# Expert groups of a mixture-of-experts stage written out one by one, with the combine summed in PSUM and the last down matrices cut into column halves

**Profiler page.** One profiled execution on the slowest core, in us unless ns is written; L12 is line 12 of the kernel. 1 busy time (PEld: TensorE's weight loads), 2 busy tenths in 40 slices (PEclk: granted clock), 3 DMA queues, 4 the chain that ended last, 5 costly groups with the idle time before them and its releaser, 6 DMA issues.

```text
span 847.0 us, 14631 instructions
## 1 busy us (share of the span) xinstructions
PE 732.3 (86%) x5989; PEld 549.3 (65%) x5989; DVE 386.7 (46%) x851; ACT 176.3 (21%) x238; POOL 121.1 (14%) x84
## 2 busy tenths in 40 slices
PE   8866997978998999898799868689989989998985
PEld 6856887874766575566587656467947665755662
DVE  4495769566122112212229999964561221222122
ACT  4541333541011101100211111253210111011012
POOL 5462451140000000000002253500000000000000
PEclk9987999979999999999999989889999999999998
DMA  9986232507999999999993221214279999999992
GB/s 290 253 242 264 101 150 100 194 6 320 420 423 421 421 421 422 421 423 422 356 371 128 73 77 51 87 48 154 87 311 421 422 422 421 422 422 422 421 422 106
DMA packets 68158, 240.54 MB, mean 284 GB/s; under 512 B 15484, under 2 KB 40088, under 8 KB 43544
## 3 DMA queue, kind: packets, MB, share of 16 engines
q1 hardware_dynamic: 66968, 237.92, 72.1%
q10 hardware_dynamic: 1152, 2.11, 0.7%
HBM read 238.96 MB, written 1.05 MB: 283 GB/s over the span
## 4 chain that ended last, share of the span: by engine, by line
PE 44%; DVE 25%; DMA 23%; issue 5%; ACT 2%; SPq 1%; POOL 0%; DVEq 0%; POOLq 0%; ACTq 0%
DMA ring<-in_moe_w_down_dram 23%; PE pair L1478 7%; PE pair L1491 7%; PE bank L1513 7%; PE bank L1367 4%; PE pair L1568 3%; PE pair L1435 3%; PE bank L1435 2%; PE bank L1524 2%; DVE XN L1285 2%; PE pair L1395 2%; PE pair L1524 2%; DVE arena L1292 1%; DVE XN L1263 1%; SPq L391 1%
## 5 line engine op out<-in xcount | busy, mean ns | idle before, releaser
L1478 PE MATMUL pair<-arena,XN 128*128 128x128 f32 x512 | 126.1, 419 | 25.8 <-DVE arena L956 25.8
L1478 PEld LDWEIGHTS pair<-arena,XN 128*128 128x128 f32 x512 | 123.1, 335 | 37.6 <-DVE arena L956 37.6
L1491 PE MATMUL pair<-ring,arena 128*32 128x256 f32 x2048 | 117.2, 381 | 0.0
L1491 PEld LDWEIGHTS pair<-ring,arena 128*32 128x32 f32 x2048 | 63.4, 110 | 42.9 <-issue 2.7
L989 DVE TENSOR_TENSOR H<-H,bank 128x512 f32<-128x512 f32 x32 | 22.0, 688 | 133.3 <-PE pair L1524 133.3
L1367 PE MATMUL bank<-ones 128*128 128x128 f32 x580 | 72.6, 286 | 4.4 <-issue 3.3
L1367 PEld LDWEIGHTS bank<-ones 128*128 128x128 f32 x580 | 70.6, 202 | 5.1 <-issue 3.9
L487 POOL TENSOR_TENSOR ring_lo<-ring,hi_parts 128x1024 fp32r<-128x1024 f32 x26 | 62.1, 2398 | 64.2 <-ACT hi_parts L625 63.9
L969 DVE TENSOR_TENSOR arena<-pair,NW 128x512 f32<-128x512 f32 x32 | 22.1, 692 | 103.7 <-PE pair L1478 103.7
L1568 PE MATMUL pair<-hi_parts 128*128 128x256 f32 x208 | 62.3, 300 | 5.6 <-DVE XT_lo L1019 2.4
L1513 PE MATMUL bank<-ring,arena 128*32 128x512 f32 x512 | 58.3, 595 | 7.4 <-DMA ring<-in_moe_w_down_dram 7.4
(11 more groups left out here) (373 smaller groups left out, 1076.7 us busy)
## 6 DMA issues: line engine op xcount, KB each, us to landing
ring<-in_moe_w_gate_dram SPq DMA_DIRECT2D x64, 1024.0 KB, 11.5
ring<-in_moe_w_up_dram SPq DMA_DIRECT2D x64, 1024.0 KB, 17.6
ring<-in_moe_w_down_dram SPq DMA_DIRECT2D x64, 1024.0 KB, 19.6
ring<-in_ab_w_in_dram SPq DMA_DIRECT2D x14, 1024.0 KB, 10.2
ring<-in_cd_w_in_dram SPq DMA_DIRECT2D x10, 1024.0 KB, 12.4
ring<-in_ab_w_out_dram SPq DMA_DIRECT2D x4, 1024.0 KB, 12.8
ring<-in_cd_w_out_dram SPq DMA_DIRECT2D x4, 1024.0 KB, 9.7
H<-in_x_dram SPq DMA_DIRECT2D x2, 512.0 KB, 3.9
```

The source lines that it names most:

```text
L1478: ins = mm(bank[c // 4][:, (c % 4) * P:(c % 4 + 1) * P], xc[:, b, c, :], S[:, b], start=b == 0, stop=b == NB - 1)
L1491: ins = mm(bank[2 + k][cols_of[r], 0:FF], XG[:, c, cols_of[r]], w[:, c, :], start=c == 0, stop=c == KC - 1)
```

**Timings so far.**

| what | value |
|---|---|
| median of 3 timed runs | 851.12 us (847.83 to 857.91) |
| the profiled execution, from first to last instruction | 847.0 us |
| TensorE busy | 732.3 us (86%), mean granted clock 0.934 |
| VectorE, ScalarE busy | 386.7 us, 176.3 us |
| expert matrices loaded | 192 transfers of 1 MB |
| chain that ended last | TensorE 44%, VectorE 25%, DMA 23% |
| copy of one half of the down product, 128x512 (ScalarE) | 597 ns |
| addition to H, 128x512 (VectorE) | 688 ns |
| matmuls of the combine, 128x512 | two records for each matmul |

**Reference program.**

```python
def hier_moe(xn, w_group, b_group, w_router, b_router, w_gate, w_up, w_down):
    ...
    combine = jnp.einsum('tk,tke->te', weights, jax.nn.one_hot(expert_id, MOE_EXPERTS, dtype=f32))
    y = jnp.zeros((t, d), f32)
    for e in range(MOE_EXPERTS):
        hid = jax.nn.silu(xf @ w_gate[e]) * (xf @ w_up[e])
        y = y + combine[:, e:e + 1] * (hid @ w_down[e]).astype(f32)
    return y.astype(xn.dtype).reshape(bsz, s, d)

def reference(x, ...):
    h = x
    for layer in range(DEPTH):
        ...
        h = h + mix
        h = h + hier_moe(rmsnorm(h, norm_ffn[layer]), ...)
    return rmsnorm(h, norm_final)
```

**Patch.** The loops over the groups become written-out code on SyncE, ScalarE, VectorE and TensorE. TensorE gathers group i + 1 between the up product of group i and the transposes of its hidden rows, and the 14 spare matmuls are gone. The combine of all eight groups adds into the same four PSUM banks (4 to 7), and H receives the sum once, block by block, each block of 128 tokens releasing the norm by itself. The four down matrices of the last group are loaded as eight transfers, first the left 512 columns of each, then the right 512, so a contiguous piece is 2 KB instead of 8 KB; the left halves count on the semaphores of the gate slots, are issued once the gate product of the last group is done, and are multiplied while the right halves are on their way. The first MoE's last left product also stands ahead of the next mixer's first loads into those slots.

```diff
             def experts(layer):
...
-                with sp.Fori(0, NQ) as i:
-                    for k in range(3):
+                for i in range(NQ):
+                    for k in range(3 if i < NQ - 1 else 2):
                         for r in range(QE):
                             s, n = slots[k * QE + r], base[k * QE + r]
-
-                            sp.wait_ge(done[s], i + (n - 1))
+                            load(ring[:, s, :], src(k, i * QE + r), s, n + i)
+                for half in range(2):
+                    cut_n = slice(half * 512, (half + 1) * 512)
+                    for r in range(QE):
+                        s, n = slots[2 * QE + r], base[2 * QE + r] + NQ - 1
+                        w = src(2, (NQ - 1) * QE + r).rearrange("p (c n) -> p c n", c=2)[:, :, cut_n]
+                        to = ring[:, s, :].rearrange("p (c n) -> p c n", c=2)[:, :, cut_n]
+                        if half == 0:
                             sp.wait_ge(done[s], n - 1)
-                            sp.dma_start(ring[:, s, :], src(k, i * QE + r)).then_inc(loaded[s], 16)
+                            sp.wait_ge(done[slots[r]], halves[r] - 1)
+                            sp.dma_start(to, w).then_inc(loaded[slots[r]], 16)
+                        else:
+                            sp.dma_start(to, w).then_inc(loaded[s], 16)
...
# VectorE
-                    for n in range(2):
-                        dve.wait_ge(sems.acc_psum, 2 * i + (2 * n0 + n + 1))
-                        for b in range(NB):
-                            hv = H[:, b, n * 512:(n + 1) * 512]
-                            ins = v.tensor_tensor(hv, hv, bank[(6 if b == 0 else 2) + n][:, :], ALU.add)
-                        ins.then_inc(sems.added, 1)
...
-                v.memset(stat[:, 15:16], 0.0).then_inc(h_ready, NB)
+                u_at = 2 * QE - 1
+                n0 = NQ * layer
+                onehot(0, main, n0, 0)
+                choice_weights(layer)
+                gathered(0, main, n0)
+                for i in range(NQ):
+                    weighted(i, main, n0, 0)
+                    if i + 1 < NQ:
+                        onehot(i + 1, main, n0, 0)
+                    if i == 0:
+                        further_lists(layer)
+                    hidden(i, main, n0, lambda: dve.wait_ge(done[slots[u_at]], i + base[u_at]))
+                    if i + 1 < NQ:
+                        gathered(i + 1, main, n0)
+                    transposed(i, main, n0)
+                    if i == 0:
                         further_blocks(layer)
...
+                def add_experts(b):
+
                     for n in range(2):
+                        hv = H[:, b, n * 512:(n + 1) * 512]
+                        ins = v.tensor_tensor(hv, hv, bank[4 + 2 * b + n][:, :], ALU.add)
+                    return ins
...
+                for b in range(NB):
+                    dve.wait_ge(main.acc_psum, NB * layer + b + 1)
+                    add_experts(b).then_inc(h_ready, 1)
...
# TensorE
+                def down(i, sems, n0, wait_loaded, finish, by_half=False):
+
+                    pe.wait_ge(sems.ht, i + (n0 + 1))
+                    if not by_half:
+                        for r in range(QE):
+                            wait_loaded(2, r)
+                    for n in range(2):
+                        if by_half:
                             for r in range(QE):
...
+                                if n == 0:
+                                    pe.wait_ge(loaded[slots[r]], 16 * halves[r])
+                                else:
+                                    wait_loaded(2, r)
                         for c in range(2):
                             for r in range(QE):
                                 w = ring[:, slots[2 * QE + r], :].rearrange("p (c n) -> p c n", c=2)
-                                ins = mm(bank[4 + n][cols_of[r], :], HT[:, c, cols_of[r]],
+                                ins = mm(bank[n][cols_of[r], :], HT[:, c, cols_of[r]],
                                          w[:, c, n * 512:(n + 1) * 512], start=c == 0, stop=c == 1)
...
+                def combine(i, sems, n0, start, stop, signal):
 
                     pe.wait_ge(sems.q, i + (n0 + 1))
                     for n in range(2):
                         pe.wait_ge(sems.y, 2 * i + (2 * n0 + n + 1))
                         for b in range(NB):
-                            ins = mm(bank[(6 if b == 0 else 2) + n][:, :], Q[:, b], Y[:, n * 512:(n + 1) * 512],
-                                     start=True, stop=True)
-                        ins.then_inc(sems.acc_psum, 1)
+                            ins = mm(bank[4 + 2 * b + n][:, :], Q[:, b], Y[:, n * 512:(n + 1) * 512],
+                                     start=start, stop=stop)
+                            if n == 1:
+                                signal(ins, b)
...
+                gather(0, main, n0)
+                for i in range(NQ):
...
+                    gate_or_up(0, i, main, n0, wait_loaded, finish)
+                    gate_or_up(1, i, main, n0, wait_loaded, finish)
+                    if i + 1 < NQ:
+                        gather(i + 1, main, n0)
+                    transposes(i, main, n0)
+                    if i + 1 < NQ:
+                        pe.wait_ge(main.xg, 2 * (n0 + i + 2))
+                    down(i, main, n0, wait_loaded, finish, i == NQ - 1)
+                    combine(i, main, n0, i == 0, i == NQ - 1,
+                            lambda ins, b: ins.then_inc(main.acc_psum, 1) if i == NQ - 1 else None)
```

More of the change, by code:

```diff
@@ L274, in plan_moe @@
                 take()
-            moe_use[layer] = (slots, base)
+            for s in slots[:QE]:
+                uses[s] += 1
+            moe_use[layer] = (slots, base, [uses[s] for s in slots[:QE]])
         plan_moe(0)
@@ L377, in experts @@
             def experts(layer):
-                slots, base = moe_use[layer]
+                slots, base, halves = moe_use[layer]
                 mats = [moe_w_gate, moe_w_up, moe_w_down]
@@ L397, in experts @@
                         sp.wait_ge(done[s], n - 1 + NQ)
+                    for r in range(QE):
+                        sp.wait_ge(done[slots[r]], halves[r])
                     with sp.Fori(0, XQ) as i:
@@ L568, in moe, with quad @@
                     tables()
-                slots, base = moe_use[layer]
-                def one(i, sems, n0, wait_gate, wait_down):
+                slots, base, halves = moe_use[layer]
+                def quad(i, sems, n0, wait_gate, wait_down):
                     wait_gate()
-                    sc.activation(SG, bank[2][:, 0:FF], ACT.Silu).then_inc(sems.silu, 1)
+                    sc.activation(SG, gate_ps, ACT.Silu).then_inc(sems.silu, 1)
                     act.wait_ge(sems.down0, i + (n0 + 1))
-                    sc.activation(Y[:, 0:512], bank[4][:, :], ACT.Copy).then_inc(sems.y, 1)
+                    sc.activation(Y[:, 0:512], bank[0][:, :], ACT.Copy).then_inc(sems.y, 1)
                     wait_down()
-                    sc.activation(Y[:, 512:1024], bank[5][:, :], ACT.Copy).then_inc(sems.y, 1)
+                    sc.activation(Y[:, 512:1024], bank[1][:, :], ACT.Copy).then_inc(sems.y, 1)
                 g_at, d_at = QE - 1, 3 * QE - 1
-                with act.Fori(0, NQ) as i:
-                    one(i, main, NQ * layer, lambda: act.wait_ge(done[slots[g_at]], i + base[g_at]),
-                        lambda: act.wait_ge(done[slots[d_at]], i + base[d_at]))
+                for i in range(NQ):
+                    quad(i, main, NQ * layer, lambda: act.wait_ge(done[slots[g_at]], i + base[g_at]),
+                         lambda: act.wait_ge(done[slots[d_at]], i + base[d_at]))
                 act.wait_ge(route_ready, layer + 1)
@@ L586, in moe @@
                     with act.Fori(0, XQ) as i:
-                        one(i, extra[layer], 0, lambda: act.wait_ge(xdone[layer], 3 * i + 1),
-                            lambda: act.wait_ge(xdone[layer], 3 * i + 3))
+                        quad(i, extra[layer], 0, lambda: act.wait_ge(xdone[layer], 3 * i + 1),
+                             lambda: act.wait_ge(xdone[layer], 3 * i + 3))
             def s5_step():
@@ L947, in moe, with onehot @@
                 route(layer)
-                slots, base = moe_use[layer]
-                def one(i, sems, n0, first, wait_up, routing=False):
+                slots, base, halves = moe_use[layer]
+                by_slot = lambda t, b: t[:, b].rearrange("p (r j) -> p r j", j=CAP)
+                def onehot(i, sems, n0, first):
                     at = bass.ds(i * QE + first, QE)
@@ L955, in one, with weighted @@
                     for b in range(NB):
-                        ins = v.tensor_tensor(S[:, b].rearrange("p (r j) -> p r j", j=CAP), slot,
+                        ins = v.tensor_tensor(by_slot(S, b), slot,
                                               posm[:, b, at].unsqueeze(2).to_broadcast([P, QE, CAP]), ALU.is_equal)
```

(103 more changed lines are left out.)

31 lines of the change are left out of this document (11 added, 20 removed).

**After the run.** New time over old: 1.0044, so close to no change.

The changed kernel is slower by a little: 853.64 us median of 20 runs (849.44 to 857.50) against 849.61 us (20 runs, 845.83 to 857.91). The ratio is 1.0044, 95% interval 1.0025 to 1.0063. The profiled execution has a span of 854.0 us where the one before had 847.0 us, so the two traces are 7.0 us apart and the medians 4.0.

A forecast was written before the change was run, and what follows sets the result against it. DMA engines were taken as the limit through both expert stages (422 GB/s), leaving the time from last landing to norm; -3.8 - 2.9 + 1.8 + 1 = about -4 to -5 us gave 846 us, range 838 to 854.

The forecast's parts named there:

- No gain from less work inside the stages: Both expert stages: written-out groups, earlier gather, dropped matmuls and PSUM sums relieve engines that wait anyway; gain nothing.
- 3.8 us won at the end of the kernel, as only half of the down product follows the last landing.: End of kernel, last landing to norm: only the right half follows, 5.3 us instead of 9.1, gain 3.8 us.
- 2.9 us won after the first layer by the earlier end of the combine.: After the first layer: TensorE's gap (3.25 us) and spare matmuls (3.52 us) stay; earlier combine end gains 2.9 us.
- 0.9 us per layer for 2 KB pieces, and 1 us for code.: Last down matrices: 2 KB pieces take 10.8 instead of 9.9 us, costing 0.9 per layer; fetching longer code about 1 us.
- The way to the slower side: Tails and some groups: TensorE idles, clock halves, late gates starve DMA queue, about 860 us; over 1% slower: chance 0.09.

**Why the prediction was wrong.**

The forecast was 846 us, 4 to 5 us less than 851, with a range of 838 to 854. The median is 853.64 against 849.61: inside the range, and on the wrong side. That it lies inside is owed to the width of the range and not to the mechanism. (A stream, below, is the time from the end of a layer's first gate product to the landing of its last down weights.) The terms added up to -3.9 us (846 is 1 us more than they give), and the two traces differ by +7.0: the norm after the first layer came out 4.7 us worse than its term, the two streams 3.3, the end 0.95, and stretches without a term the last 2.0.

**The main cause of the measured outcome is a stall of TensorE in the norm between the layers, which costs the changed kernel more than it cost the one before.** Behind the first expert stage TensorE jumps over a branch for further expert groups. With that branch left out (with a wait and a register load ahead of it) the changed kernel took 844.00 us and the kernel before 844.19 us. The rest of the change then comes out even, and not because it does nothing: in the traces without the branch the two streams of expert weights are 5.8 us longer (430.80 against 425.03) and the two tails 5.6 us shorter (2.66 in the norm between the layers, 2.92 at the end). On top of that the branch took 8.5 us of the norm in the changed kernel and 4.1 in the one before (9.6 and 4.5 by the medians), and the difference of 4.4 us is about the 4.0 by which the change lost.

Behind the branch the trace shows 4.67 + 1.66 us of idle time without a releaser, where there had been 3.25. With the next mixer's loads held back, so that the DMA engines were idle, the gaps fell to 1.81 and 0.23 us: the code behind the branch waits behind the mixer's weights (about 350 GB/s at share 1.10). Each gap ends 1.35 to 1.52 us behind the end of a 16 KB packet of code, and with idle DMA engines that packet started 2.9 us earlier. After the stall the granted clock is 0.50, and all 18 spare matmuls stand there, 24 of their 36 records taking 4.58 us where 36 take 4.18 at the full clock. With those matmuls taken out the time was 848.73 us. The Trainium skill states, in "Runtime: NRT & Kernel Launch", section "Instruction fetch mechanics", that a taken branch beyond the part already fetched has to get its code by a DMA first. The runs without the branch and with idle DMA engines agree. The same paragraph says that kernels prefer to be unrolled; here the written-out groups, together with the rest of the change, brought nothing, with the branch (853.64 against 849.61 us) or without it (844.00 against 844.19).

Step by step:

- *No gain from less work inside the stages* (written-out groups, fewer matmuls and additions). Right: TensorE lost 32 us of busy time and the streams did not get shorter; they stayed at 421 to 422 GB/s in their middle.
- *3.8 us won at the end of the kernel, as only half of the down product follows the last landing.* The mechanism is right, the size is off: 2.85 us (16.55 to 13.70). The step took one combine matmul of 0.9 us between copy and signal; in the program the combine of the left half stands behind the right half's product, so three of four run first (2.79 us), and from landing to norm it is 6.2 us and not 5.3.
- *2.9 us won after the first layer by the earlier end of the combine.* Wrong, and the step that turned the sign: it took the gap of 3.25 us and the spare matmuls as fixed. The stretch grew from 18.35 to 20.11 us. Without the branch on either side it falls from 14.28 to 11.62, and the stall takes more than that. That these 2.7 us are close to 2.9 is in part luck: behind the last landing the combine ends 1.7 us earlier (5.70 us after it instead of 7.41), and the other 1.0 is won behind the combine.
- *0.9 us per layer for 2 KB pieces, and 1 us for code.* Mis-sized: the streams grew by 3.07 and 3.00 us, 6.1 instead of 2.8. With the last down matrices loaded whole and the rest of the change in place it was 0.9 and 1.3; the halves are the other 2.2 and 1.7. When the left halves were allowed to start early the pieces moved at 386 GB/s (the forecast had 388) and the second stream fell by 1.05 us, the first by nothing. So in the second layer it is about 1.3 with the halves left out, 0.7 for the pieces and 1.0 for loads issued too late. In the first layer the 2.2 us are not taken apart: there the early left halves also let 1.14 MB of the next mixer's weights start ahead of the last landing. That the 0.9 and 1.3 us are fetched code is argued and not shown. The 22 additional code packets took 24.2 us of one DMA engine's time, 1.5 us of all sixteen, nearly all of it inside the streams; by that estimate most of the 2.2 us is theirs.
- *Late loads.* The prediction left out that the last left halves wait for the last gate product, which now comes after a gather, a down product and a combine: the loads went out at 825.05 us, 3.5 us ahead of the landing of the up matrices, and the rate fell to 272 GB/s. That is the 1.0 us above.
- *The way to the slower side* was said to be idle stretches that halve the clock until gates come too late. Half of it happened: the product of up matrices in the changed kernel took 6.33 us instead of 3.66 in a group, and with the matrices whole the last down product took 5.34 instead of 3.64. The streams did not run short in their middle (421 to 422 GB/s). At their end the slow product counts: from that product of 6.33 us to the end of the last gate product the chain that ended last stays on TensorE but for 0.7 us, so the additional 2.7 us also delayed the last left halves, whose late issue cost 1.0 us in all in the second layer.

The Trainium skill, "Perfetto Trace Analysis", section "DMA Optimizations", says that cutting transfers may end the task sooner if the DMA engines are mostly idle. Here they are full (share 1.01), and the split still ended the second layer 1.7 us sooner than whole matrices did in the otherwise changed kernel: the halves lengthened the stream by 1.7 us and gave 3.4 at the end (17.13 to 13.70). But 1.7 of these 3.4 only undo the slow clock of the whole product, so by this estimate nothing would be left at the full clock, which fits the condition.

Open: why the stall is longer behind written-out code than behind the loop with the same branch. The traces say this much: the code packet starts as long after the start of the combine in both (6.0 us before, 5.8 after), but before the change 15 of the 36 records of spare matmuls ran in the meantime, after it none, and a second packet (424.85) holds up the rest. So it seems to be a matter of where the program falls into pieces of 16 KB; no run varied the place or length of the code alone. The mixer and routing stretch is 1.15 us longer in the trace; there 32 records of spare matmuls took 5.41 us against 3.82, which is the clock, and of the other kernels with the change only the one with the left halves issued early showed it.

**What to carry to other kernels.**

Work that stands behind a jump in an engine's program is only as early as its code. Look for idle time without a releaser right behind a branch, see what the DMA engines carry just then, and keep spare matmuls (or anything not needed) from standing between the branch and the next real work. When a last load is split to shorten a tail, count everything in program order between the landing and the signal, and everything that its issue now waits for.

**What the runs showed of the hardware.**

- Behind a branch past unexecuted code TensorE was idle for 4.67 + 1.66 us with the DMA engines at 350 GB/s, and for 1.81 + 0.23 us with them idle.
- Code came in packets of 16 KB, which took 1.1 to 1.25 us with busy and with idle DMA engines; TensorE went on 1.35 to 1.52 us behind the end of a packet that it had waited for (nine gaps in five traces).
- After 4.67 us of idleness the granted clock was 0.50 in the next stretch; after 1.81 us it was still 1.00. After about 2 us ahead of a down product it was 0.50 too, where half-clock work had come before.
- The changed kernel spread over 8.1 us and the one before over 12.1 in 20 runs each, and over 3.0 us in 8 runs and 2.6 in 10 (842.67 to 845.67, 842.87 to 845.46) once the branch is out: most of the spread seems to come with the branch.
